# Cross-attention of a decoder step: one summing matmul per head, and a new order for the sample softmax, value loads and scalings

### What does this kernel compute?

```python
hm = _rmsnorm(x, norm_mem_g)
qm = jnp.einsum('btd,dc->btc', hm, w_qm).reshape(b, t, MEM_HEADS, MEM_HEAD_DIM)
s = jnp.einsum('bthd,bmhd->bhtm', qm, mem_k) * (MEM_HEAD_DIM ** -0.5)
p = jax.nn.softmax(s, axis=-1)
ctx = jnp.einsum('bhtm,bmhd->bthd', p, mem_v).reshape(b, t, D_MODEL)
x = x + jnp.einsum('btc,cd->btd', ctx, w_om)
hf = _rmsnorm(x, norm_ffn_g)
a = jax.nn.relu(jnp.einsum('btd,df->btf', hf, w_up))
x = x + jnp.einsum('btf,fd->btd', a * a, w_down)
```

### Which lines change?

The two exponential tiles of a head (two halves of the 256 memory tokens) are added by VectorE into a single tile `es` (`pair`), and `ssum` then multiplies `es` by ones in one matmul in place of two. `es` is one buffer, so `pair` waits for the sum before it. The samples' exponential stands ahead of the inverse in iteration 8, and the transposes of their probabilities go from between the output tiles of iteration 8 to iteration 9. The values of the samples start in iteration 10, with two or three per iteration, twelve of them inside the loop, where there were ten; loads 8 to 11 now precede the fourth MLP weight load. The scaling of the MLP's first two token blocks is put in iterations 12 to 15, four tiles each.

```diff
--- before.py
+++ after.py
@@ -32,7 +32,8 @@
     KV_BUF[_item] = _i % 7 if _i < 22 else (_i - 21) % 3
     KV_BEFORE[_item] = next((o for o in reversed(KV[:_i]) if KV_BUF[o] == KV_BUF[_item]), None)
 KEYS_AT = {it: (2 * it, 2 * it + 1) for it in range(8)}
-VALUES_AT = {9: (0, 1), 10: (2, 3), 11: (4, 5), 12: (6,), 13: (7,), 14: (8,), 15: (9,)}
+HFFN_AT = {12: ((0, range(0, 4)),), 13: ((0, range(4, 8)),), 14: ((1, range(0, 4)),), 15: ((1, range(4, 8)),)}
+VALUES_AT = {10: (0, 1, 2), 11: (3, 4), 12: (5, 6), 13: (7, 8), 14: (9, 10), 15: (11,)}
 
 
 class Counts:
@@ -260,6 +261,7 @@
         qdiag = qD[:].rearrange("p (c s k) -> p c s k", c=8, k=17)[:, :, :, 0]
         qzero = qD[:].rearrange("p (i k) -> p i k", k=17)[:, :, 1]
         Es = at("Es", [128, 256], F32, 189440)
+        es = at("es", [128, NB], BF16, 190464)
         sqs2, rstds2, ctxTs, mxs, nmx, sms, rsm, Ps, cr = row([
             ("sqs2", [128, 8, NS], BF16), ("rstds2", [128, NS], F32), ("ctxTs", [128, 8, NS], BF16), ("mxs", [128, 1], F32),
             ("nmx", [128, 1], F32), ("sms", [128, 1], F32), ("rsm", [128, 1], F32), ("Ps", [128, 256], BF16), ("cr", [128, 256], BF16)], 199936)
@@ -673,8 +675,8 @@
 
             def ssum(b, h):
                 ps = take(("sum", b, h))
-                p.wait_ge(*S.at("ps_out_act", ("s", b, h, 1)))
-                mms(ps[:, :], [ones_bf[:]] * 2, [ex[b % 2][:, 2 * h + mt, :] for mt in range(2)]).then_inc(*S.inc("ps_full", ("sum", b, h)))
+                p.wait_ge(*S.at("es", (b, h)))
+                e.matmul(ps[:, :], lhsT=ones_bf[:], rhs=es[:], start=True, stop=True).then_inc(*S.inc("ps_full", ("sum", b, h)))
 
             def out(b, ct):
                 ps = take(("out", b, ct))
@@ -793,13 +795,13 @@
                     if h == 3 and b + 3 < 4:
                         take(("n2", b + 3), nring)
                         sums(("n2", b + 3), sq2, NB, (0, 1))
+                    if it == 9:
+                        s_turn("sP", Ps, S.at("Ps", 0))
                     s_keys(KEYS_AT.get(it, ()))
                     s_values(VALUES_AT.get(it, ()))
                     out(b, 2 * h)
                     if b + 1 < 4:
                         ssum(b + 1, h)
-                    if it == 8:
-                        s_turn("sP", Ps, S.at("Ps", 0))
                     out(b, 2 * h + 1)
 
 
@@ -841,13 +843,12 @@
             up(0, 0, 0)
             take(("n3", 3), nring)
             sums(("n3", 3), sq2, NB, range(4))
-            s_values((10, 11))
+            s_values((12,))
             up(0, 0, 1)
-            s_values((12,))
+            s_values((13,))
             up(0, 1, 0)
-            s_values((13,))
+            s_values((14,))
             up(0, 1, 1)
-            s_values((14,))
             down(0, 0)
             for i, (p_, b) in enumerate(STEPS[1:-1]):
                 p2, b2 = STEPS[i + 2]
@@ -1192,6 +1193,9 @@
                     it = 4 * b + h
                     if b + 1 < 4:
                         exps(b + 1, h)
+                    if it == 8:
+                        a.wait_ge(*S.at("nmx", 0))
+                        act(Es[:], psS[:, 0:256], AF.Exp, scale=1.0 / 16.0, bias=nmx[:], accum_out=sms[:]).then_inc(*S.inc("Es", 0))
                     if b + 1 < 4:
                         inverse(b + 1, h)
                     if h == 0 and b + 2 < 4:
@@ -1207,9 +1211,6 @@
                         sqr2(("n2", b + 3), (b + 3) * NB, (0, 1))
                     if h == 3 and b + 3 < 4:
                         sqr2(("n2", b + 3), (b + 3) * NB, (2, 3))
-                    if it == 8:
-                        a.wait_ge(*S.at("nmx", 0))
-                        act(Es[:], psS[:, 0:256], AF.Exp, scale=1.0 / 16.0, bias=nmx[:], accum_out=sms[:]).then_inc(*S.inc("Es", 0))
 
 
             done = []
@@ -1507,6 +1508,13 @@
                     s_pool()
 
 
+            def pair(b, hh):
+
+                v.wait_ge(*S.at("ps_out_act", ("s", b, hh, 1)))
+                if (b, hh) != (0, 0):
+                    v.wait_ge(*S.at("ps_full", ("sum", b, hh - 1) if hh else ("sum", b - 1, 3)))
+                e.tensor_tensor(out=es[:], in0=ex[b % 2][:, 2 * hh, :], in1=ex[b % 2][:, 2 * hh + 1, :], op=ALU.add).then_inc(*S.inc("es", (b, hh)))
+
             def normalise(b, hh):
                 v.wait_ge(*S.at("rinv", (b, hh)))
                 for mt in range(2):
@@ -1562,6 +1570,8 @@
             mixed(b, 0)
             mixed(b, 1)
             s_mix()
+            pair(0, 0)
+            pair(0, 1)
             normalise(0, 0)
             add_x(b, 0)
             add_x(b, 1)
@@ -1571,7 +1581,9 @@
             add_x(b, 3)
             v.wait_ge(*S.at("hT", "s"))
             add_s("swo")
+            pair(0, 2)
             normalise(0, 1)
+            pair(0, 3)
             for kt_ in range(8):
                 ps = take(("B", kt_, 0))
                 if kt_ == 0:
@@ -1595,15 +1607,16 @@
                         s_max()
                     if it == 9:
                         s_diag()
+                    if b + 1 < 4:
+                        pair(b + 1, hh)
                     add_out(b, 2 * hh)
                     if it == 8:
                         s_probs()
                     if b + 2 < 4 and hh in (1, 2):
                         hmid(b + 2, range(3 * hh - 3, 3 * hh))
                     add_out(b, 2 * hh + 1)
-                    if b == 3:
-                        hffn(0, range(2 * hh, 2 * hh + 2))
-            hffn(1)
+                    for fb, of in HFFN_AT.get(it, ()):
+                        hffn(fb, of)
             hffn(2)
             hffn(3)
 
@@ -1783,15 +1796,15 @@
             ffn_load(0, 0)
             kv_load("value", 6)
             g_.wait_ge(*S.at("kv_used", ("value", 2)))
+            kv_load("value", 7)
             ffn_load(0, 1)
-            kv_load("value", 7)
             g_.wait_ge(*S.at("kv_used", ("value", 4)))
             ffn_load(0, 2)
-            kv_load("value", 8)
-            kv_load("value", 9)
+            for s in range(8, 12):
+                kv_load("value", s)
             g_.wait_ge(*S.at("ps_full", ("out", 3, 7)))
             ffn_load(0, 3)
-            for s in range(10, NS):
+            for s in range(12, NS):
                 kv_load("value", s)
             ffn_load(1, 0)
             g_.wait_ge(*S.at("kv_used", ("value", NS - 1)))
```

### What does the profiler show before the change?

The page is one execution under the profiler, slowest core; times in us unless marked ns, Lnnn a source line. Parts: engine busy times, 40 slices in busy tenths (PEclk is TensorE's granted clock), DMA queues, the critical chain, the costliest instruction groups (busy, mean ns, idle before and its releaser), DMA issues.

```text
span 948.5 us, 16299 instructions; the slowest of 8 cores (941.1 to 948.5 us)
## 1 busy us (share of the span) xinstructions
PE 869.5 (92%) x5937; PEld 523.7 (55%) x5965; DVE 374.5 (39%) x687; ACT 415.9 (44%) x726; POOL 177.0 (19%) x244
## 2 busy tenths in 40 slices
PE   1877998998999899979889999999999999999995
PEld 0655886776675544434334556655656556655563
DVE  2555564565564654523732222122221122213345
ACT  2454555645484544434353333533434332345542
POOL 4471614545654111101000000000000000000000
PEclk9997999999999999989989999999999999999998
DMA  8996262402205989656572255220045000001123
GB/s 185 196 208 101 76 153 41 158 1 68 69 25 90 161 123 155 123 89 100 102 131 46 45 89 90 46 44 1 7 84 90 1 1 1 1 1 79 79 80 123
DMA packets 24814, 77.32 MB, mean 82 GB/s; under 512 B 4224, under 2 KB 8608, under 8 KB 21792
## 3 DMA queue, kind: packets, MB, share of 16 engines
q0 software_dynamic: 12816, 55.66, 33.5%
q1 hardware_dynamic: 11920, 20.61, 6.4%
HBM read 113.34 MB, written 13.34 MB: 134 GB/s over the span
## 4 chain that ended last, share of the span: by engine, by line
PE 81%; DVE 5%; DMA 5%; ACT 3%; issue 3%; POOL 1%; DVEq 0%; ACTq 0%; POOLq 0%
PE ps L359 77%; DMA Vb<-cv 3%; DMA xT<-xp 2%; DVE hT L1290 1%; ACT sq L881 1%; PE ps L581 1%; PE ps L838 1%; ACT ez L881 1%; POOL rst L1697 0%; PE ps L714 0%; PE ps L735 0%; ACT rst L881 0%; DVE hm L1290 0%; PE ps L386 0%; DVE cum L1310 0%
## 5 line engine op out<-in xcount | busy, mean ns | idle before, releaser
L359 PE MATMUL ps<-hfT,wup 128*128 128x452 bf16 (+1 forms) x1280 | 232.2, 342 | 2.4 <-DVE hfT L1290 2.4
L359 PE MATMUL ps<-a,wdn 128*128 128x452 bf16 (+1 forms) x1280 | 227.6, 337 | 0.0
L1628 DVE TENSOR_TENSOR xT<-ps,xT 128x452 f32<-128x452 f32 (+1 forms) x160 | 93.8, 587 | 289.7 <-PE ps L359 289.7
L359 PEld LDWEIGHTS ps<-hfT,wup 128*128 128x128 bf16 x1280 | 125.8, 99 | 104.6 <-issue 9.3
L359 PEld LDWEIGHTS ps<-a,wdn 128*128 128x128 bf16 x1280 | 123.9, 97 | 100.0 <-issue 0.2
L881 ACT ACTIVATE rr<-ps 128x452 f32<-128x452 f32 (+1 forms) x160 | 82.0, 513 | 216.9 <-PE ps L359 216.5
L881 ACT ACTIVATE a<-rr 128x452 bf16<-128x452 f32 (+1 forms) x160 | 87.5, 547 | 14.9 <-ACT rr L881 0.4
L359 PE MATMUL ps<-ex,B 128*128 128x512 bf16 x246 | 60.3, 387 | 3.1 <-DVE ex L1514 1.8
L359 PE MATMUL ps<-hm,A 128*128 128x512 bf16 x254 | 58.2, 382 | 2.3 <-DVE hm L1290 2.3
L881 ACT ACTIVATE sq<-xT 128x1024 bf16<-128x1024 f32 (+1 forms) x38 | 45.2, 1226 | 18.7 <-DVE xT L1521 8.9
L1521 DVE TENSOR_TENSOR xT<-ps,xT 128x512 f32<-128x512 f32 x32 | 22.1, 690 | 71.2 <-PE ps L359 71.1
(11 more groups left out here) (223 smaller groups left out, 1017.2 us busy)
## 6 DMA issues: line engine op xcount, KB each, us to landing
Kb<-ck POOLq DMA_DIRECT2D x16, 512.0 KB, 11.3
Vb<-cv POOLq DMA_DIRECT2D x16, 512.0 KB, 8.7
wup<-w_up POOLq DMA_DIRECT2D x8, 1024.0 KB, 11.2
wdn<-w_down POOLq DMA_DIRECT2D x8, 1024.0 KB, 11.1
y_p<-yH SPq DMA_DIRECT2D x8, 904.0 KB, 3.6
xT<-xp POOLq DMA_DIRECT2D x4, 1024.0 KB, 24.6
xT<-xp SPq DMA_DIRECT2D x4, 1024.0 KB, 9.6
wout<-w_out POOLq DMA_DIRECT2D x1, 2048.0 KB, 48.5
```

The source lines that it names most:

```text
L359: i = e.matmul(out, lhsT=lhs[k], rhs=rhs[k], start=k == 0, stop=k == len(lhs) - 1)
L1628: e.tensor_tensor(out=xv, in0=ps[:, 0:n_], in1=xv, op=ALU.add).then_inc(*S.inc("ps_out_dve", ("dn", p_, b, ct)))
```

### How long did it take before?

| what | us |
|---|---|
| median of three runs (950.4 to 1077.98) | 957.73 |
| the profiled execution's own time | 950.09 |
| its span on the slowest core, core 2 (cores: 941.1 to 948.5) | 948.5 |
| TensorE matmul busy in the span | 869.5 (92%) |
| VectorE busy | 374.5 (39%) |
| ScalarE busy | 415.9 (44%) |
| TensorE matmul busy from 380 to 420, granted clock 0.91 | 34.62 of 40 |
| TensorE matmul busy from 480 to 500, granted clock 0.83 | 18.17 of 20 |

### Faster or slower?

The edit cost 0.7% of the run time.

The changed kernel takes 961.87 us against 955.49 us for the kernel before: a ratio of 1.007, with a 95% interval of 1.0052 to 1.0087. It is slower, by about 6 us.

What follows compares the result with a forecast made beforehand. The prediction took TensorE to bound the kernel (matmuls busy 92% of the span). Gains of 17 us less losses of 16 gave about 1 us off an execution of 950; it named 951 us as likeliest, range 939 to 963.

Steps and rivals of the forecast that it cites:

- this wait: First sum of the cross-attention: TensorE waits some 8 us for VectorE's addition, queued behind the samples' mixing.
- the later pairs: Pairs 2 and 3, queued behind the samples' output projection: TensorE waits about 1 us there.
- the wait for the values among the MLP's first matmuls: Values among the MLP's first matmuls waited 2.54 us for their load; this should go.
- the low clock behind the first wait: Behind the first sum's wait, ahead of the loop: 1 or 2 us more at a lower clock.
- The samples' transposes: Iteration 8: their 4.68 us wait for probabilities goes, with about 1 us of slow matmuls: 5.7 us gained.
- Twelve summing matmuls less: In the loop: one summing matmul less per head, about 0.2 us each, 2.5 us gained for twelve.
- The MLP's first matmuls: Waits of 2.37 us for hfT and 2.54 for values go, clock gives back up to 4.4: some 9 us.
- The values moved forward: Value 8 wanted in iteration 13, some 5 us earlier, and value 10 soon after its buffer frees: 6 us lost.
- The wait for value 10: Value 10 is wanted in the iteration after its buffer comes free; part of 6 us put on value waits.
- strongest way to the other side: Both new waits fall in full, clock stays low behind each, gaps before the MLP remain, loads late: 980 us.

### Why was the prediction wrong?

The main cause of the slower time is one wait: the first sum of the cross-attention needs an addition that stands in VectorE's queue behind the samples' mixing, which itself waits for GpSimd. TensorE stops for 7.52 us, and the 16 matmuls behind the stop take 6.29 us in place of 3.62, at a granted clock of 0.50 for the first 5 us. With this wait added alone to the kernel before, the cores that kept their full clock needed 10 us more ahead of the loop (58 in place of 48 us). With the two additions moved ahead of the mixing, and nothing else undone, the changed kernel took 947.07 us, 0.9956 of the kernel before, where it had stood at 1.007.

The prediction had this wait, and named its place and reason: some 8 us, 1 or 2 behind it, and 1 at the later pairs, 10 in all. It measured 11. What it forecast for the whole was a small gain, 17 us gained against 16 lost, on an execution of 950. That sum gives 949 us; the 951 us named as the likeliest time lies on the other side of 950 and does not follow from it. The measured 961.87 us lies in the range of 939 to 963 by the width of that range, on the side of slower. Two steps failed: the wait for the values among the MLP's first matmuls did not go, and the low clock behind the first wait was not the 1 or 2 us allowed for it. Term by term, with cores 0 to 3 and 4 to 7 as the two dies:

- The samples' transposes waited in iteration 8 of the loop; that was to go, 5.7 us. The wait went. On cores 0 to 3 the loop as a whole gives 5 us back: this wait, the shorter sums and the wait for the MLP's scaled input (`hfT`), less the new wait for value 8.
- Twelve summing matmuls less, 0.2 us each, were to give 2.5 us. About right in size: put alone into the kernel before, the single matmuls shortened the loop by 3.3 us. Between the two changed kernels without the first wait, the one with single matmuls has the shorter loop by 1.9 us (122.0 and 123.9 us), although it waits longer for value 8 (6.01 against 3.35 us on core 2).
- The MLP's first matmuls were to stop waiting for `hfT`, and the values among them for their load: some 9 us with the clock. This is the first step that failed. One half came true: 2.37 us of waiting are gone, and the 32 matmuls take 6.27 us on core 2 in place of 7.95. The other half did not. Moving loads 8 to 11 ahead of the fourth MLP weight load left value 12 behind it, and that weight load is issued only after the loop's last output tile. TensorE takes value 12 at the very place where it took 11. The wait at that place was 0.19 to 3.38 us on the eight cores before and is 2.17 to 5.22 now; the 2.54 us of the forecast was core 2's. On core 2 it is still 2.30 us, on core 7 3.73, with 7.69 and 8.68 us for the matmuls behind it. Of the 9 us 3 to 4 came in the median of either die: 2.4 of waiting, the rest clock. Why value 12 is late is read from the trace; no run issued that load earlier.
- The values moved forward were to cost 6 us. The wait for value 8 took 4.46 to 6.88 us on the eight cores, and the 16 matmuls behind it 1.4 to 2.7 more, so the term was a little small. The wait for value 10 that the prediction also expected did not come; iteration 13 already ran late. Undoing this move together with the first wait gained 3 us more than undoing the wait alone, not 6: the loop took 113.7 in place of 122.0 us, but two values more were waited for among the MLP's first matmuls, 39.5 in place of 34.8 us there.
- For the clock the sum had 1 or 2 us just behind the first wait. This is the second step that failed, as a whole term was missing. On cores 4 to 7 the clock was 0.94 to 0.96 on average from 345 to 400 us and 0.93 to 0.95 from 400 to 430, long after the wait. The loop takes 126.5 us there against 121.6 on cores 0 to 3, and the slowest core sets the time: 960.4 us on core 7 against 955.0 on the slowest of cores 0 to 3. With the two additions moved ahead no core has this low clock.

The prediction did name such an outcome as its strongest way to the other side: the clock stays low behind the new waits, and the gaps before the MLP remain because its loads are still late. It put 980 us on that, and 0.07 on being slower by over 2%. A milder form of it came.

Together, as an estimate from the medians of cores 4 to 7 in the two traces: about 6 us that did not come among the MLP's first matmuls, 4 to 5 of clock in the loop, 1 more ahead of it and 1 to 2 in the rest make up the 13 us between the 1 us gained by forecast and the 12 by which the slowest core's span grew (948.5 to 960.4 us). The medians, 955.49 and 961.87 us, are only 6 apart, as the traced execution of the kernel before, at 950.09 us, is short for that kernel. The forecast of next to no change rested on gains and losses of 17 and 16 us that nearly cancel; the loss had the firmer rows.

The half of the change without the additions gained 3 us by itself (948.01 against 951.34 us). The additions and single matmuls gain 2 to 3 more in the loop, but with the first wait removed they still cost 2 us ahead of it, so the whole kernel is then little better: 0.9956 of the kernel before against 0.9965 without them. One position in VectorE's queue cost more than both halves gain.

### What carries over to other kernels?

When a step moves from the bottleneck engine to an idle one, look at what stands ahead of it in that engine's program order, not at how idle the engine is: here VectorE was idle for 12.95 us and the 0.42 us addition still came 7.5 us late. Place the first use separately from the steady loop. Moving some loads forward in a queue does not help the next one behind them: check which item now comes last, behind the large transfer, and what that transfer itself waits for.

### What did the runs show of the hardware?

A stop of all cores ahead of dense matmuls went with a low clock of groups of cores for 100 us and more. In the kernel before with the one wait added, core 1's windows read as follows (start and end, then the columns of the windows shown earlier: busy time and instructions of TensorE, weight loads, VectorE, ScalarE and GpSimd, granted clock, DMA share, GB/s):

```profile
312.00:313.00 1.00, 1.00 (x4) 0.41 (x3) 0.00 (x0) 0.91 (x2) 0.00 (x0) 0.50 1.17 186
...
316.00:317.00 1.00, 1.00 (x6) 0.43 (x5) 0.00 (x0) 0.37 (x1) 0.00 (x0) 1.00 1.08 164
...
322.00:324.00 2.00, 2.00 (x11) 1.45 (x10) 0.00 (x0) 0.62 (x1) 0.00 (x0) 0.50 0.77 131
...
326.00:328.00 2.00, 2.00 (x18) 1.66 (x16) 1.23 (x2) 0.00 (x0) 0.00 (x0) 0.81 0.02 4
```

After the 7.2 us stop the clock is 0.50, which is 1.2 GHz, for some 3 us, then 1.00, which is 2.4 GHz. It falls to 0.50 once more behind a shorter gap and then settles at 0.81, which is neither of the two. It reads 0.81 in every 10 us slice from 350 to 420 us on cores 0 to 3, 6 and 7, while cores 4 and 5 read 1.00 in all of them. One matmul of 128x512 takes 436 ns there against 379 ns on core 4. In the changed kernel's trace the same level comes and goes: core 7 reads 0.81 in every 1 us slice from 360 to 363 and from 375 to 380 us, and 1.00 from 350 to 359.

The Trainium skill, in TensorE: Matmul & The Clock Gate, section Seeing it yourself, tells of a current limiter that takes a whole die to 13/16 of the clock, 81.2%, once three of its cores run dense matmuls. The level agrees with the 0.81 here. That it takes a whole die agrees only at times: in the changed kernel's execution of 1096.69 us all of cores 4 to 7 had a mean clock of 0.813 to 0.816, but in the kernel with the values put back it was one pair of cores in each execution. And in the MLP, from 510 to 900 us, all eight cores of the changed kernel's trace ran dense at 0.99 to 1.00. The measurement decides.

How often it occurred: some group of cores had a mean clock under 0.97 while others stayed above in all eight executions of the changed kernel, all six with its values put back, four of five of the kernel before with the additions alone and all four of it with the wait alone. All these kernels have the wait: 22 of 23 executions. It was so in none of four with the two additions moved ahead, one of four with the values put back as well, one of six of the changed kernel without the additions, and one of the sixteen of the kernel before that ran beside these: 3 of 30 without the wait. So adding the wait alone was enough to make it frequent, but it also occurs without it. How the wait leads to it, which cores are hit, and why the changed kernel has 0.96 where others have 0.945, stay open.

The addition of two bf16 tiles of 128x512 took 0.42 us on VectorE, where I had put 0.7 from the scaling of a bf16 tile by an f32 one (0.68 us). The Trainium skill, in VectorE: DVE Perf Modes, section The perf-mode tier table, has tensor_tensor run twice as fast on bf16 in SBUF as on f32; the trace agrees in direction, 0.42 against 0.68 us.
